# An eighth weight buffer, and one chunk of weights in each of two page buffers, in a hybrid decoder step on eight cores

## The edit

The ring of first buffers has 8 places instead of 7. Its room comes from small tensors that now share addresses (q and q_sq with conv_s and conv; o_t, o_s, o_dec and o_row with att_t and tmp). The two page buffers also serve as `once_0` and `once_1`, each for one chunk of weights, the first two due from chunks 35 and 36 on that fall to them; SyncE waits for the last pieces of values there. The rows of x move from the page buffers' place to that of the probabilities, and are loaded when po_mm shows these to be done; the squares (x2_n) take the page buffer's place. o_dec is zeroed after the values, and VectorE waits for the rows of x at the first residual.

```diff
-RAW, HI, AHEAD = 7, 3, 2
+RAW, HI, AHEAD = 8, 3, 2
...
-MORE, SPARE = 4, 2
+MORE, SPARE, ONCE = 4, 2, 2
...
     free += [(V0 + 3, RAW + MORE), (U3 + 3, RAW + MORE + 1)]
+    once = RAW + MORE + SPARE
+    free += [(V0 + 3, once), (V1, once + 1)]
     homes, freed = [], []
     for i in range(N_CHUNKS):
         at = min(free)
-        free[free.index(at)] = (i + 1, at[1])
+        free.remove(at)
+        if at[1] < once:
+            free.append((i + 1, at[1]))
         homes.append(at[1])
         freed.append(at[0])
...
+IN_SUMS, IN_X2_N = HOME.index(RAW + MORE + SPARE), HOME.index(RAW + MORE + SPARE + 1)
+assert IN_SUMS < ATT + 2 and IN_X2_N < ATT + 4
...
-        (x2, sums_c), (page,), (x_raw,) = aliased(
-            [("x2", [NO, D], F32), ("sums_c", [2 * NO, D], F32)],
+        (x2_n, sums_c), (once_1, once_0), (once_1_lo, once_0_lo), (page,), (x_raw,) = aliased(
+            [("x2_n", [NO, D], F32), ("sums_c", [2 * NO, D], F32)],
+            [("once_1", [P, CW], F32), ("once_0", [P, CW], F32)],
+            [("once_1_lo", [P, CW], F32R), ("once_0_lo", [P, CW], F32R)],
             [("page", [P, RING, GRP * D_ATTN], F32)],
             [("x_raw", [P, KT, T], F32)])
...
-        (x2_n,), (prob, prob_t), (page_x, spare_1), (_, spare_1_lo), (key_t, score) = aliased(
-            [("x2_n", [NO, D], F32)],
+        (x2,), (prob, prob_t), (page_x, spare_1), (_, spare_1_lo), (key_t, score) = aliased(
+            [("x2", [NO, D], F32)],
...
-        (att_t,), (tmp,) = aliased([("att_t", [P, N_PAGES, 4, 16], F32)], [("tmp", [P, 4, T], F32)])
+        (att_t,), (o_t, o_s, o_dec, o_row), (tmp,) = aliased(
+            [("att_t", [P, N_PAGES, 4, 16], F32)],
+            [("o_t", [P, N_H, NO], F32), ("o_s", [P, N_H, NO], F32), ("o_dec", [P, 2 * P], F32), ("o_row", [P, 2 * P], F32)],
+            [("tmp", [P, 4, T], F32)])
...
-        q = sb("q", [P, N_H, NO])
-        q_sq = sb("q_sq", [P, N_H, NO])
+        (conv_s, conv), (q, q_sq) = aliased([("conv_s", [P, 8, NO], F32), ("conv", [P, 8, NO], F32)],
+                                            [("q", [P, N_H, NO], F32), ("q_sq", [P, N_H, NO], F32)])
...
                 if FREED[i]:
                     sp.wait_ge(w_used, FREED[i])
+                if i == IN_SUMS:
+                    sp.wait_ge(page_used, 2 * PIECES - 1)
+                if i == IN_X2_N:
+                    sp.wait_ge(page_used, 2 * PIECES)
...
             pool.memset(q_blk[:], 0.0).then_inc(zeroed, 1)
-            pool.memset(o_dec[:], 0.0).then_inc(zeroed, 1)
...
             pool.dma_start(ext_out, ext[:, :, :]).then_inc(ext_done, 16)
+            pool.wait_ge(page_used, 2 * PIECES)
+            pool.memset(o_dec[:], 0.0).then_inc(zeroed, 1)
...
-            pool.wait_ge(page_used, 2 * PIECES)
+            pool.wait_ge(po_mm, 1)
             pool.dma_start(x2[:, :], x_own).then_inc(own_in, 16)
...
             def add_residual(nb):
                 cols = slice(BLK * nb, BLK * (nb + 1))
+                if nb == 0:
+                    dve.wait_ge(own_in, 16)
                 dve.wait_ge(x2_mm, nb + 1)
...
-            dve.wait_ge(own_in, 16)
             dve.wait_ge(v_kept_ok, 2)
```

More of the change, by code:

```diff
@@ L211, in build_step @@
         ext = sb("ext", [P, 8, 2 * PRE + NO])
-        conv = sb("conv", [P, 8, NO])
-        conv_s = sb("conv_s", [P, 8, NO])
         ln_s = sb("ln_s", [P, NO])
         o_op = sb("o_op", [P, KT, 2, NO], F32R)
[L216 to L219, removed]
         att_new = sb("att_new", [P, 4, 16])
@@ L248, in build_step @@
         pages_ok = sem("pages_ok")
-        raw_in = [sem(f"raw_in{r}") for r in range(RAW + MORE + SPARE)]
+        raw_in = [sem(f"raw_in{r}") for r in range(RAW + MORE + SPARE + ONCE)]
         page_in = [sem(f"page_in{r}") for r in range(RING + 1)]
@@ L309, in raw_at @@
                 return more[:, HOME[i] - RAW, cols]
-            return (spare_0, spare_1)[HOME[i] - RAW - MORE][:, cols]
+            return (spare_0, spare_1, once_0, once_1)[HOME[i] - RAW - MORE][:, cols]
         def lo_at(i, cols=slice(0, CW)):
@@ L317, in lo_at @@
                 return more_lo[:, HOME[i] - RAW, cols]
-            return (spare_0_lo, spare_1_lo)[HOME[i] - RAW - MORE][:, cols]
+            return (spare_0_lo, spare_1_lo, once_0_lo, once_1_lo)[HOME[i] - RAW - MORE][:, cols]
         def page_at(i):
@@ L1322, in _ @@
                     dve.wait_ge(q_v, 1)
-                    dve.wait_ge(zeroed, 2)
+                    dve.wait_ge(zeroed, 1)
                     for hg in range(2):
```

## The computation

```python
h = rms_norm(x, attn_norm)
q, k, v, u = split(h @ w_in)                # w_in 2048 x 5120: q, k, v of 1024, u of 2 x 1024
q, k = rms_norm(q, q_norm), rms_norm(k, k_norm)
o = softmax(q1 k1^T) v - lam * softmax(q2 k2^T) v      # 8 heads; decode: keys, values by page table
c = silu(layer_norm(depthwise_conv31(a * sigmoid(g)))) # u = a | g
x = x + [0.8 * rms_norm(o), c] @ w_out      # 2048 x 2048
y = x + relu(rms_norm(x, mlp_norm) @ w_up)**2 @ w_down # 2048 x 8192, 8192 x 2048
```

## Baseline

| | before |
|---|---|
| median of 3 runs | 681.66 us |
| the profiled execution: its time, span of its slowest core | 686.59 us, 684.7 us |
| spans of the 8 cores in it | 670.9 to 684.7 us |
| PE, DVE, ACT busy (slowest core) | 81%, 74%, 62% |
| DMA | 214.81 MB, mean 314 GB/s |
| chain that ended last | DMA 36%, PE 33%, DVE 9%, ACT 7%, issue 7% |
| issue to landing, median | chunks in raw 18.3 us, more 31.6 us, spare 29.4 us; x_own 9.3 us |

### Its profile

How to read it: one execution, slowest core, us unless ns; L and a number is a source line. 1 busy time by engine, 2 the same in 40 slices (tenths; PEclk the granted TensorE clock), 3 DMA queues, 4 the chain that set the end, 5 groups by cost and what they waited for, 6 DMA issues and landing times.

```text
span 684.7 us, 8894 instructions; the slowest of 8 cores (670.9 to 684.7 us)
## 1 busy us (share of the span) xinstructions
PE 554.3 (81%) x3068; PEld 373.8 (55%) x3068; DVE 508.8 (74%) x401; ACT 426.9 (62%) x364; POOL 54.5 (8%) x45
## 2 busy tenths in 40 slices
PE   0999999999998899896789888676667676677675
PEld 0877699766577896443454555344334344444443
DVE  2788454456698858896698899777777877777787
ACT  4677623457523268786677787665665666665765
POOL 0002001112468200000000000000000000000000
PEclk9888888888899999998899999999999999999999
DMA  8999976688999599999999999999999999999992
GB/s 237 329 346 330 336 255 205 231 270 275 340 334 336 192 314 316 330 333 347 340 343 342 334 338 345 348 341 327 332 340 345 344 343 336 336 345 344 342 331 96
DMA packets 33820, 214.81 MB, mean 314 GB/s; under 512 B 3516, under 2 KB 3772, under 8 KB 9292
## 3 DMA queue, kind: packets, MB, share of 16 engines
q1 hardware_dynamic: 31056, 195.80, 84.8%
q0 software_dynamic: 2720, 18.44, 8.3%
HBM read 213.00 MB, written 1.23 MB: 313 GB/s over the span
## 4 chain that ended last, share of the span: by engine, by line
DMA 36%; PE 33%; DVE 9%; issue 7%; ACT 7%; SPq 6%; DVEq 0%; POOL 0%; ACTq 0%; POOLq 0%
DMA raw<-w_all 19%; DMA spare<-w_all 8%; ACT w_hi L972 6%; SPq L343 6%; DMA more<-w_all 5%; DVE w_lo L1233 4%; DMA page<-cache_v,rows 4%; PE acc L509 3%; PE acc L511 3%; PE acc L510 3%; PE aux L891 3%; PE aux L533 2%; PE aux L892 2%; PE acc L914 2%; DVE more_lo L1233 2%
## 5 line engine op out<-in xcount | busy, mean ns | idle before, releaser
L1233 DVE TENSOR_TENSOR w_lo<-raw,w_hi 128x2048 fp32r<-128x2048 f32 x116 | 270.7, 2340 | 83.5 <-ACT w_hi L972 83.1
L972 ACT CAST w_hi<-raw 128x2048 fp32r<-128x2048 f32 x116 | 220.1, 1902 | 97.7 <-DMA raw<-w_all 48.4
L891 PE MATMUL aux<-w_hi,x_op 128*72 128x512 f32 x256 | 104.8, 409 | 44.7 <-DVE w_lo L1233 21.8
L1233 DVE TENSOR_TENSOR more_lo<-more,w_hi 128x2048 fp32r<-128x2048 f32 x43 | 98.3, 2288 | 20.8 <-ACT w_hi L972 20.5
L914 PE MATMUL acc<-w_hi,h_op 128*100 128x512 f32 x248 | 72.3, 414 | 50.4 <-DVE w_lo L1233 23.1
L972 ACT CAST w_hi<-more 128x2048 fp32r<-128x2048 f32 x43 | 81.6, 1904 | 28.0 <-DMA more<-w_all 22.9
L509 PE MATMUL acc<-a,w_hi 128*128 128x276 f32 x256 | 79.9, 312 | 18.6 <-DVE w_lo L1233 17.9
L914 PEld LDWEIGHTS acc<-w_hi,h_op 128*100 128x100 f32 x248 | 37.1, 168 | 85.0 <-issue 75.6
L891 PEld LDWEIGHTS aux<-w_hi,x_op 128*72 128x72 f32 x256 | 36.9, 144 | 84.8 <-issue 67.8
L510 PE MATMUL acc<-a,w_hi 128*128 128x276 f32 x256 | 77.3, 302 | 0.0
L511 PE MATMUL acc<-a,w_lo 128*128 128x276 f32 x240 | 72.6, 302 | 0.0
(11 more groups left out here) (236 smaller groups left out, 703.8 us busy)
## 6 DMA issues: line engine op xcount, KB each, us to landing
raw<-w_all SPq DMA_DIRECT2D x116, 1024.0 KB, 18.3
more<-w_all SPq DMA_DIRECT2D x44, 1024.0 KB, 31.6
spare<-w_all SPq DMA_DIRECT2D x23, 1024.0 KB, 29.4
x_raw<-x_t SPq DMA_DIRECT2D x4, 552.0 KB, 17.4
raw<-w_all SPq DMA_DIRECT2D x4, 256.0 KB, 27.1
cst<-constants POOLq DMA_DIRECT2D x1, 420.0 KB, 15.7
ext_out<-ext POOLq DMA_DIRECT2D x1, 384.0 KB, 10.3
x<-x_own POOLq DMA_DIRECT2D x1, 288.0 KB, 9.3
```

Source lines behind the costliest of these rows:

```text
L891: mm(aux[0:2 * NO, b % 2, :], op, w_hi[:, i % HI, cols], start=kt == 0, stop=False)
L972: copy(w_hi[:, i % HI, :], raw_at(i)).then_inc(hi_ok, 1)
L1233: v.tensor_tensor(lo_at(i), raw_at(i), w_hi[:, i % HI, :].bitcast(F32), ALU.subtract).then_inc(lo_ok, 1)
```

## Timing with the edit

Faster: a run takes 1.2% less time than it did.

The changed kernel takes 674.86 us (median of 4 runs, 672.79 to 684.95) against 682.71 us (681.52 to 685.33) beside it: ratio 0.9878, 95% interval 0.9849 to 0.9906, so 6.4 to 10.3 us less. Runs in which one die shows a lower clock and a longer span, as that of 684.95 us, are left out of all ratios and all means over runs. Repeated on another chip beside 681.41 us, it took 671.89 us, ratio 0.9867 (0.9843 to 0.9892).

What follows compares the result with a forecast made beforehand. The DMA engines landing the last of 184 chunks were taken to set the end: 681.7 - 9.3 (three chunks at 3.1 us moved ahead) + 1 (crowded gathers, holes not wholly filled) = 673.4 us, range 670.5 to 679.

Steps and rivals of the forecast that it cites:

- The engines idle while v is multiplied, as no buffer is free.: At the 8 chunks of v: TensorE busy 21.0 of 23.0 us, DMA share down to 0.67 (core 0), 0.84 (core 4).
- Each chunk moved ahead is worth 3.1 us, three of them 9.3 us.: Weight stream before v's hole ends: 1.049 MB / 338 GB/s = 3.1 us per chunk, three chunks save 9.3 us.
- The eighth buffer lands its chunk before v's hole.: Weight stream ahead of v: the ring's eighth buffer lets one more chunk land before the hole, 3.1 us of DMA work.
- v's hole: The stretch where v is multiplied and the DMA engines partly idle for lack of a free buffer: 0.33 x 23 us on core 0.
- The 18 us of idle time: Core 0 ahead of v: 0.26 x 71 us of idle DMA engines, part of the 26 us counted as room.
- From 245 us on the engines are busy without a gap.: From 245 us to the end: DMA engines stay busy, as at 400 to 500 us (share 1.00, 338 GB/s).
- One microsecond off for crowded gathers and unfilled holes.: Around v: about 1 us of the gain lost to gathers sharing engines with weights and to holes not wholly filled.
- The new waits and the later load of x hardly bite.: Values are used up about when their buffers' chunks may start; the 9.3 us load of x ends before the first residual.
- The way to a slower time: At v: SyncE's in-order waits hold later weights while gathers come late, some 12 us; about 684 us, no separate chance given.

## Looking back

### Why the prediction was right

The main cause is lead. The end of this kernel is set by a stream of 184 chunks of weights, and the change lets three more chunks land before the last long pause of the DMA engines. With the eighth buffer alone the kernel took 3.4 us less than before (ratio 0.9950), with the two page buffers' chunks alone 5.9 us less (0.9913), with neither but all other moves the same (0.9996). 3.4 + 5.9 = 9.3 us, and the whole change brought 8.3 us on one chip (0.9878) and 9.1 us on another (0.9867). The lead can be seen as bytes: with the eighth buffer alone 1.2 MB more had landed by 300 us than with the moves alone, and 1.2 MB more by 640 us.

- *The engines idle while v is multiplied, as no buffer is free.* Right. Their idle time between 200 and 250 us fell from 8.6 us (cores 4 to 7) to 2.6 us (all cores) with the change, while TensorE stayed as busy (21 of 23 us).
- *Each chunk moved ahead is worth 3.1 us, three of them 9.3 us.* Right within the noise: 3.4 us (1.9 to 4.8) for one, 5.9 us (3.9 to 7.9) for the two in the page buffers. Averaged over all cores and runs the mean span fell by 3.4 us for the one, 5.0 us for those two and 8.2 us for all three, so the full price was paid for the eighth buffer and about 1 us less than the price where the page buffers took both chunks.
- *The eighth buffer lands its chunk before v's hole.* Right, but not in the stretch that the forecast pointed to (100 to 171 us): with that buffer alone idle time vanished between 20 and 100 us, 2.0 us before and 0.2 us after, and it fell only from 8.2 to 7.3 us between 100 and 171 us. The 18 us of idle time that the forecast read there on core 0 belong to a core at a granted clock of 0.81; cores 4 to 7, at 1.00, idled 8.2 us.
- *From 245 us on the engines are busy without a gap.* This step failed. It was read from the kernel before, and held there. After the change the engines idle for 1.4 to 4.1 us between 300 and 345 us on every core. When TensorE stalls at the MLP's start, SyncE waits some 7.6 us for a buffer, in the kernel before as well; but the page buffers take one chunk each and never again, so three more chunks are ahead with only one more buffer to hold them (14 lasting ones, before 13). By this count two transfers fewer are under way when the wait begins, and they run out before it ends. The runs follow the count: 2.4 to 3.2 us idle with an excess of two chunks (the change; the page chunks alone), 0.2 to 0.3 us with one (the eighth buffer and one page chunk), 0.0 to 0.1 us with none (the eighth buffer alone, the moves alone, the kernel before).
- *One microsecond off for crowded gathers and unfilled holes.* The right size, for another reason in the main. TensorE's waits for pages of values between 165 and 222 us, averaged over the 8 cores, were 4.0 us before the change and 4.2 us after, 4.6 us with the moves alone and 5.1 us for the whole change on the other chip: at most about half a microsecond. 2.6 us of v's hole stayed open, and the new hole took about 1 us of the gain. The page "DMA: Bandwidth & Descriptors" of the Trainium skill (Issuing engines are not separate DMA queues) has transfers started from different queues interleave on the same 16 engines; the waits do not contradict it, but differ too little between the kernels to show it.
- *The new waits and the later load of x hardly bite.* Right. The first chunk for a page buffer started 2.8 us after the one ahead of it on core 4, the second without a delay; x started at 256.9 us, took 9.9 us, and was first needed at 280.6 us. The way to a slower time, gathers that hold up the queue by some 12 us, did not come about.

The forecast of 673.4 us stands against 674.86 us. Its gain, 681.66 - 673.4 = 8.3 us, was the measured one (1.22% of 682.71 us is 8.3 us); that they agree to a tenth is luck, as the interval is 6.4 to 10.3 us and the other chip gave 9.1 us. The rest of the difference is that the kernel before itself took 682.71 us beside it, and not 681.66 us.

That the stream sets the end shows in the stretch from 345 to 640 us: a DMA share of 1.00 and 339 to 342 GB/s on every core of every kernel but one (0.99 on one core). The page "HBM Reference" of the Trainium skill (Specifications (TRN2)) puts a core's share at about 358 GB/s with both cores of a pair streaming; the trace of the change stays 5% below it, at 339 GB/s.

### What to carry to other kernels

When transfers set the end, find the last stretch in which the DMA engines idle: each chunk that can land before it was worth about one chunk's transfer time here, even in a buffer that is used only once. Then look for the next place where the consumer stalls, and compare the lead gained with the buffers that last until there, since a hole that did not exist before can open (here it took about a third of one chunk's worth). Moving tensors to make room cost nothing here, as the new waits ended before their data was needed.

### What the runs showed that was not expected

- The new hole cost less than it looks. In it the page chunks alone lost most of their lead (2.2 MB ahead at 300 us, 0.8 MB at 345 us), yet the mean span fell by 5.0 us of the 6.2 us that two chunks are worth. In the traced execution 2.4 us came back as less idle time in the last 24 us; why is open.
- The idle times of a trace belong to its own execution. With both page chunks the median was 1.5 us below that with one, while the two traced executions took 671.4 and 671.5 us: set beside the medians, their net of 0.4 us of idle time would seem to explain too little.
- At the MLP's start TensorE waits 3.9 us and its granted clock falls to 0.50, in both kernels. The 16 matmuls of the first chunk of w_down take 6.7 us there, and SyncE starts no transfer for some 7.6 us. Before the change enough transfers were under way to bridge that; after it they were not.
